# A two-layer hybrid decoder step: the causal masks of the attention as a select on GpSimd, and another order of emission

### Which function is being tuned?

```python
def window_attention(q, k_full, v_full, n_prefix_valid, sinks):
    ...
    dist = q_idx[:, :, None] - key_idx[:, None, :]
    allowed = (dist >= 0) & (dist <= WINDOW) & (key_idx[:, None, :] >= WINDOW - n_prefix_valid)
    scores = jnp.where(allowed[None, :, None, None, :, :], scores, -jnp.inf)
    ...
    p = jnp.exp(scores - m)
    denom = jnp.sum(p, axis=-1, keepdims=True) + jnp.exp(sink - m)
    out = jnp.einsum('bnkgqs,bnskd->bnqkgd', (p / denom).astype(v_full.dtype), vb)
```

### What does the change do?

The masking matmul stays only for the block of mask 2 (two blocks, whose mask depends on the core's role). For the other blocks GpSimd sets the forbidden entries of the exponentials to zero with `affine_select`, signals `sel`, and the PV matmuls wait for that. The constants of the order of emission are changed too.

```diff
--- before.py
+++ after.py
@@ -23,16 +23,16 @@
 NPASS = 8
 WGRP = [(0, 512), (512, 768), (768, 1280), (1280, 1792), (1792, 2304), (2304, 2816)]
 BLOCKED = 'blocked'
-LAG = 9
+LAG = 8
 UPLEAD = 1
 KT_AFTER = 'P5'
 LEAD = 3
-FRONTS = {'KE': 1, 'H2S': 1, 'OTA': 1, 'SC': 1, 'SU': 0, 'OO': 1, 'AT': 1, 'OTH': 1, 'QE': 0, 'PV': 0, 'OW': 1}
-PACE = {'P5': 1.4, 'P0': 1.09, 'NONE': 0.37, 'KP4': 0.71, 'SJ3': 0.85, 'SPV': 1.61, 'OO': 0.6, 'KLN': 1.74, 'KT': 1.15, 'SQK': 0.76, 'AT': 1.12, 'SJ1': 1.01, 'P3': 1.02, 'BG': 0.73, 'P1': 1.07, 'KM': 0.53, 'P2': 1.04, 'SEND': 1.39, 'KP3': 1.64, 'SA': 0.21, 'KSTATS': 0.43, 'H2S': 0.95, 'OTA': 1.17, 'KU': 0.87, 'CUM': 0.91}
-XEARLY = 5
+FRONTS = {'KE': 1, 'H2S': 0, 'OTA': 1, 'SC': 1, 'SU': 0, 'OO': 0, 'AT': 1, 'OTH': 2, 'QE': 0, 'PV': 0, 'OW': 1}
+PACE = {'P5': 1.4, 'P0': 0.87, 'NONE': 0.37, 'KP4': 1.19, 'SJ3': 0.87, 'SPV': 1.61, 'OO': 0.6, 'KLN': 1.72, 'KT': 1.15, 'SQK': 1.89, 'AT': 1.12, 'SJ1': 1.01, 'P3': 1.02, 'BG': 0.73, 'P1': 1.07, 'KM': 0, 'P2': 0.96, 'SEND': 1.41, 'KP3': 0.96, 'SA': 0, 'KSTATS': 0.67, 'H2S': 0.94, 'OTA': 1.17, 'KU': 0.48, 'CUM': 1.22, 'KE': 1.19, 'QT': 0.92}
+XEARLY = 3
 SCALE_AT, BLEND_AT = 'P5', 'BG'
 GROUPS = (3, 3, 5, 6, 5, 6, 5, 6, 6)
-CAST_RATE = (0, 1, 2, 2, 2, 1, 3, 3, 0)
+CAST_RATE = (0, 0, 2, 0, 2, 0, 1, 2, 0)
 CASTS = ([('in', 1, i) for i in range(6)] + [('o', 1, i) for i in range(2)]
          + [(w, 1, p) for p in range(NPASS) for w in ('up', 'dn')]
          + [('in', 2, i) for i in (3, 4, 1, 0, 2, 5)] + [('o', 2, i) for i in range(2)]
@@ -68,7 +68,7 @@
         return self
 
     matmul = transpose = activation = tensor_tensor = tensor_scalar = tensor_scalar_mul = step
-    tensor_scalar_add = tensor_copy = scalar_tensor_tensor = reciprocal = memset = step
+    tensor_scalar_add = affine_select = tensor_copy = scalar_tensor_tensor = reciprocal = memset = step
     dma_start = dma_start_transpose = then_inc = wait_ge = tensor_tensor_scan = step
 
 
@@ -278,7 +278,7 @@
                 if bi == 0:
                     ub = use('b2')
                     t['pv'].append(ub)
-                pend = dict(g=g, psi=psi, u=u, n=n, kp=kp, bi=bi, nb=nb, ub=ub)
+                pend = dict(g=g, psi=psi, u=u, n=n, kp=kp, bi=bi, nb=nb, ub=ub, mk=mk)
                 yield 0
         add('PV', t, **pend)
         yield 1
@@ -378,8 +378,8 @@
         if k > 0:
             add('LX', t, src=src, src2=stored.get(('x1', NM + t['i'])) if t['part'] == 3 else None)
 
-    rate_part = {0: 0.585, 1: 0.638, 3: 0.688, 4: 0.462}
-    rate_k, rate_s, rate_f = 1.009, 1.769, 2.061
+    rate_part = {0: 0.585, 1: 0.638, 3: 0.495, 4: 0.456}
+    rate_k, rate_s, rate_f = 0.971, 1.663, 2.028
     rate = [0.0]
 
     def mixer():
@@ -876,7 +876,7 @@
         o_kv, o_ck, o_ns, st_st, st_ld, vc_ld = sig('o_kv'), sig('o_ck'), sig('o_ns'), sigs('st_st', 3), sigs('st_ld', 3), sigs('vc_ld', 2)
         fb_full, fb_done = sig('fb_full'), sigs('fb_done', 2, 2)
         bb_full, bb_done = sig('bb_full'), sigs('bb_done', 3, 1)
-        pv_part, foi_done, spv_done = sig('pv_part'), sig('foi_done'), sig('spv_done')
+        pv_part, foi_done, spv_done, sel = sig('pv_part'), sig('foi_done'), sig('spv_done'), sig('sel')
         mb_full, mb_done, usq_done = sig('mb_full', 1), sigs('mb_done', 3, 3), sig('usq_done')
         wu_st, wd_st, w_cast = sigs('wu_st', 3), sigs('wd_st', 2), sigs('w_cast', 2)
         win_hw, wo_hw = sigs('win_hw', 6), sigs('wo_hw', 2)
@@ -1069,11 +1069,15 @@
                     if t['part'] == 3 and t['i'] == 0:
                         en.wait_ge(merged, 'm')
                     en.wait_ge(bb_done[psi], s['u'] - 1)
-                    e.matmul(BB[psi][:], lhsT=kT[kp][g][:], rhs=qT[t['par']][:], start=True, stop=False)
-                    e.matmul(BB[psi][:], lhsT=identb[:], rhs=bc(negm[:, s['mk'], :], 1, [128, 4, 128]), start=False, stop=True).then_inc(bb_full.h, bb_full.up((psi, s['u'])))
+                    ins = e.matmul(BB[psi][:], lhsT=kT[kp][g][:], rhs=qT[t['par']][:], start=True, stop=s['mk'] != 2)
+                    if s['mk'] == 2:
+                        ins = e.matmul(BB[psi][:], lhsT=identb[:], rhs=bc(negm[:, 2, :], 1, [128, 4, 128]), start=False, stop=True)
+                    ins.then_inc(bb_full.h, bb_full.up((psi, s['u'])))
                 elif kd_ == 'PV':
                     psi, kp, bi, nb = s['psi'], s['kp'], s['bi'], s['nb']
                     en.wait_ge(bb_done[psi], s['u'])
+                    if s['mk'] != 2:
+                        en.wait_ge(sel, s['n'])
                     en.wait_ge(vac_rdy, t['k'])
                     if bi == 0:
                         en.wait_ge(bb_done[2], s['ub'] - 1)
@@ -1872,6 +1876,13 @@
                         own(e.tensor_scalar(out=S[0][:], in0=S[0][:], scalar1=mB, scalar2=None, op0=ALU.mult))
                         en.wait_own()
                     e.tensor_copy(out=Sp[:], in_=S[0][:]).then_inc(sp_rdy.h, sp_rdy.up(t['k']))
+                elif kd_ == 'SC':
+                    psi = s['psi']
+                    if s['mk'] != 2:
+                        en.wait_ge(bb_done[psi], s['u'])
+                        sign = 1 if s['mk'] == 0 else -1
+                        e.affine_select(out=pT[psi][:], in_=pT[psi][:], pattern=[[0, 4], [sign, 128]], compare_op=ALU.is_ge, fill=0.0, base=0,
+                                        channel_multiplier=-sign).then_inc(sel.h, sel.up(s['n']))
                 elif kd_ == 'SF':
                     en.wait_ge(fb_done[t['kt'] % 2], t['kt'])
                     en.wait_ge(bb_done[0], t['ba'])
```

### What does the profiler show before the change?

The page is one execution under the profiler, slowest core; times in us unless marked ns, Lnnn a source line. Parts: engine busy times, 40 slices in busy tenths (PEclk is TensorE's granted clock), DMA queues, the critical chain, the costliest instruction groups (busy, mean ns, idle before and its releaser), DMA issues.

```text
span 2782.7 us, 53609 instructions; the slowest of 8 cores (2747.6 to 2782.7 us)
## 1 busy us (share of the span) xinstructions
PE 2501.9 (90%) x16249; PEld 1428.8 (51%) x16249; DVE 1515.7 (54%) x3176; ACT 1331.4 (48%) x3322; POOL 846.9 (30%) x1292
## 2 busy tenths in 40 slices
PE   2678897999999989999999999989898889999898
PEld 1345554565555545555555555545454445555454
DVE  0334444555655567555666554555465445567556
ACT  1555454555556533455555534454356555543312
POOL 2433232223334210334344302222243554420000
PEclk8799999999999999999999999999999889999999
DMA  9628787669677988589979762263225322245622
GB/s 143 104 95 137 154 191 190 167 166 194 149 152 134 196 191 244 158 195 183 178 156 189 191 222 72 99 185 138 91 100 170 119 84 77 57 122 167 200 98 95
DMA packets 268468, 414.15 MB, mean 149 GB/s; under 512 B 73264, under 2 KB 189152, under 8 KB 258400
## 3 DMA queue, kind: packets, MB, share of 16 engines
q1 hardware_dynamic: 170160, 334.44, 37.1%
q0 software_dynamic: 98032, 76.29, 22.9%
HBM read 396.65 MB, written 143.65 MB: 194 GB/s over the span
## 4 chain that ended last, share of the span: by engine, by line
PE 66%; DMA 10%; ACT 8%; issue 6%; DVE 5%; POOL 3%; SPq 1%; ACTq 0%; DVEq 0%; POOLq 0%
PE MB L1192 17%; PE MB L1200 17%; PE FB L972 13%; PE BB L1105 5%; DMA w_in_sb<-w_in 2%; PE FB L993 1%; PE FB L1017 1%; PE FB L1019 1%; DMA w_ub<-wu 1%; DMA wu<-w_up 1%; PE BB L977 1%; PE FB L1024 1%; POOL ft L1834 1%; ACT uT L1445 1%; DMA w_db<-wd 1%
## 5 line engine op out<-in xcount | busy, mean ns | idle before, releaser
L1192 PE MATMUL MB<-hTm,wu 128*128 128x384 bf16 (+4 forms) x4608 | 713.6, 300 | 53.2 <-DMA wu<-w_up 17.9
L1200 PE MATMUL MB<-wd,uT 128*128 128x512 bf16 (+1 forms) x2880 | 731.2, 383 | 21.6 <-DVE xacc L1684 10.1
L972 PE MATMUL FB<-w_in_sb,hT 128*128 128x512 bf16 (+1 forms) x2504 | 569.5, 372 | 53.5 <-DMA w_in_sb<-w_in 42.4
L1684 DVE SCALAR_TENSOR_TENSOR xacc<-MB,r2t,xacc 128x512 f32<-128x512 f32 (+1 forms) x720 | 531.5, 745 | 145.3 <-PE MB L1200 133.9
L1677 DVE TENSOR_TENSOR uT<-uT 128x384 bf16<-128x384 bf16 (+4 forms) x576 | 262.8, 458 | 611.0 <-ACT uT L1445 608.8
L1192 PEld LDWEIGHTS MB<-hTm,wu 128*128 128x128 bf16 x4608 | 423.7, 99 | 284.6 <-issue 79.8
L1445 ACT ACTIVATE uT<-MB 128x384 bf16<-128x384 f32 (+4 forms) x576 | 244.7, 427 | 518.8 <-PE MB L1192 516.8
L1200 PEld LDWEIGHTS MB<-wd,uT 128*128 128x128 bf16 (+1 forms) x2880 | 268.9, 100 | 289.6 <-issue 49.3
L972 PEld LDWEIGHTS FB<-w_in_sb,hT 128*128 128x128 bf16 x2504 | 244.2, 100 | 306.9 <-issue 83.3
L1225 ACT ACTIVATE ft<-FB,sstat 128x512 f32<-128x512 f32 x135 | 92.7, 687 | 244.0 <-PE FB L972 237.1
L1105 PE MATMUL BB<-w_o_sb,tq 128*128 128x512 bf16 x720 | 176.7, 391 | 3.2 <-ACT tq L1370 2.9
(11 more groups left out here) (210 smaller groups left out, 3467.8 us busy)
## 6 DMA issues: line engine op xcount, KB each, us to landing
wu<-w_ub SPq DMA_DIRECT2D x128, 512.0 KB, 5.1
wd<-w_db SPq DMA_DIRECT2D x64, 1024.0 KB, 6.8
X<-x SPq DMA_DIRECT2D x53, 512.0 KB, 5.4
xp<-X SPq DMA_DIRECT2D x45, 512.0 KB, 4.9
xacc<-xp SPq DMA_DIRECT2D x43, 512.0 KB, 5.9
x<-xacc SPq DMA_DIRECT2D x32, 512.0 KB, 5.5
w_ub<-w_up POOLq DMA_DIRECT2D x32, 512.0 KB, 16.7
w_db<-w_dn POOLq DMA_DIRECT2D x16, 1024.0 KB, 27.1
```

Source lines behind the costliest of these rows:

```text
L972: ins = e.matmul(FB[fb % 2][:, 0:c1 - c0], lhsT=hT[:, kc, :], rhs=w_in_sb[:, kc, c0:c1], start=(kc == 0), stop=(kc == 7))
L1192: ins = e.matmul(MB[m % 3][:, 0:ntok], lhsT=wu[:, kc, f0:f0 + 128], rhs=hTm[:, kc, s['c0']:s['c0'] + ntok], start=(kc == 0), stop=(kc == 7))
L1200: ins = e.matmul(MB[m % 3][0:np_, :], lhsT=uT[s['ui']][:, fc, s['off']:s['off'] + np_], rhs=wd[:, fc, half * 512:(half + 1) * 512], start= ...
L1684: e.scalar_tensor_tensor(out=xh, in0=MB[m % 3][0:np_, :], scalar=r2t[0:np_, t['g']:t['g'] + 1], in1=xh, op0=ALU.mult, op1=ALU.add).then_in ...
```

### How long did it take before?

| what | value |
|---|---|
| time, median of 3 runs (lowest, highest) | 2776.61 us (2773.87, 2812.44) |
| profiled execution: its time, span of its slowest core | 2783.8 us, 2782.7 us |
| spans of the eight cores | 2747.6 to 2782.7 us |
| busy: TensorE matmul / VectorE / ScalarE / GpSimd | 2501.9 / 1515.7 / 1331.4 / 846.9 us |
| chain that ended last: PE / DMA / ACT / issue / DVE / POOL | 66 / 10 / 8 / 6 / 5 / 3 % |

### Faster or slower?

About level: a run takes 0.45% more time than it did.

The changed kernel takes 2788.31 us (median of 12 runs, lowest 2785.86) against 2781.45 us of the kernel before: a ratio of 1.0045, 95% interval 1.0025 to 1.0064. It is slower, by about 12 us; 2753 us had been forecast. The ratios in this document compare only executions in which no die of the chip ran at a lower clock than the other, while the medians are over all executions, so the difference of the medians, 7 us, is smaller than the ratio says.

The account below looks back on a forecast made before the run. The prediction took TensorE to bound the kernel almost everywhere. From 2776.6 us it took off 35 us for masking matmuls and added 12 us for new waits, with the new order at zero: 2753 us, between 2715 and 2795 us.

Parts of the forecast that it names:

- What bounds the kernel: Whole kernel: TensorE is the bound almost everywhere, busy 2501.9 of 2782.7 us, with 66% of the chain of waits.
- The saving in the stream: TensorE's stream in the softmax blocks: 168 masking matmuls removed at 0.21 us each save 35 us.
- The duration of a select: GpSimd, 128x512 bf16: 1144 ns as for the nearest operation on the same tile, perhaps less with one source operand.
- The failed step: Between exponential and PV matmuls: a tile's last block, called tightest, has about 2.7 us, enough for a 1.1 us select.
- 12 us for new waits: TensorE before PV: selects add 12 us of waits, about half as much again as the 25.5 us for exponentials.
- The strongest way to the other side: GpSimd's in-order queue reaches selects late: half of 168 exposed by 1.14 us adds 96, 2837 us; slower by over 2%: 0.08.
- The second failed step: Block constants, pace and weight casts shift waits of MLP and projections: priced at zero, with most of the range for it.

### Why was the prediction wrong?

**The main cause.** The change swapped an instruction of 0.21 us that waits for nobody for one that stands in GpSimd's in-order queue, between ScalarE's exponential and TensorE's PV matmuls. In the changed kernel TensorE waits 49.2 us for the selects. When the selects stay in the queue but work on a spare tile, so that TensorE doesn't wait for them, the kernel takes 0.992 of the time of the kernel before instead of 1.0045. The rest of the loss is the new order of emission itself, the changed constants that say in which order the steps follow ("old order" is that of the kernel before): with the masking matmuls kept, it makes the kernel 0.79% or 22 us slower. So the sum, in shares of the time before, is: order +0.79% (22 us), masking matmuls out -1.16% (32 us), selects with their wait in +0.82% (23 us), together the +0.45% that was measured (each share is the step from one run to the next, so the sum is no check on them). The last two are each uncertain by about 0.3% or 8 us; taken against the kernel with the spare tile instead of the one with neither masks nor selects, the selects' wait is worth 1.3% or 35 us.

**What bounds the kernel: right as far as it went.** TensorE was called the bound, at 90% busy. But a saving there counts only where it doesn't wait for something else next. With the old order and no masks at all, TensorE was busy 39 us less and idle 37 us more, and the ratio was 0.9996 (0.9975 to 1.0016). With the new order the same removal gave 32 us. The same 168 matmuls were worth next to nothing or 32 us, by what came after them.

**The saving in the stream: right as busy time.** 168 x 0.21 = 35 us was forecast. With nothing but the masking matmuls taken out, TensorE's busy time fell by 39.1 us with the old order and by 36.0 us with the new one (2484.8 to 2448.8). The 38.9 us between the two kernels of the change are not the masks alone: the new order moved the busy time by itself, from 2501.9 to 2484.8 us with the masks kept. The page "TensorE: Matmul & The Clock Gate" of the Trainium skill (section "Step-by-step: what each phase is for") gives a back-to-back gap of 216 ns for 512 columns; the starts in the trace of the kernel before, 0.21 and 0.22 us apart around a masking matmul, agree. What failed was to book the 35 us of busy time as 35 us of kernel time.

**The duration of a select: too high.** 1.14 us was taken from a two-operand operation; the select took 0.64 us. This erred on the safe side and decided nothing.

**The failed step: "has about 2.7 us in which 1.1 us fits, even behind one other GpSimd operation of 1.3 us", and 12 us for new waits.** The prediction took the room between exponential and PV matmuls from the last block of one tile, called it the tightest, and set GpSimd's share of 30% beside it; it did not look at what stands ahead of each select in the queue. The block was not the tightest: in the trace of the kernel before, 42 of 170 blocks have less than 1.1 us of room and half of them less than 2.7 us, and the 21 waits of TensorE for an exponential were a sign of it. With the selects and the order of the kernel before, TensorE waited 139.5 us for selects, 50 times, up to 8.0 us, and the kernel took 4.5% longer. In one such wait, two operations of 1.26 us and one of 2.84 us stood ahead of the select, and the first had itself just waited for ScalarE. With the new order the longest wait was 12.7 us, behind a weight cast whose issue waited 8.79 us for an earlier transfer. The page "PSUM — Partial Sum Buffer" of the Trainium skill (section "Engine vs sequencer instructions") calls the queues of ScalarE, VectorE and GpSimd strict FIFOs; these rows show what that does to a short operation that is needed soon. With VectorE doing the same step at the same place the loss was 1.5% instead of 4.5%.

The 12 us look close when the whole change is compared: TensorE's waits before PV went from 50.2 to 60.3 us. That is luck. The new order had taken them down to 13.4 us, and the selects put 47 us on top.

The strongest way to the other side that the prediction named, half of the selects exposed by a whole duration (2837 us), was this mechanism. It had the place right and got the size wrong for both orders.

**The second failed step: the new order "put at zero".** It costs 22 us with masking matmuls, and it is what makes the selects bearable: with selects it turns a ratio of 1.0454 into 1.0045. With it only 14 of 170 blocks have less than 1.1 us of room. It cuts TensorE's waits before PV from 50.2 to 13.4 us where masks are matmuls, and pays with longer waits for tiles of the recurrence: for `KC` 13.5 to 23.7 us, for `kd` 7.7 to 22.0 us, for `tq` 1.5 to 13.8 us. The two parts of the change can't be added up one by one; 1.0454 and 1.0079 taken together would be slower than either, and the measured kernel is 1.0045.

**What stays open.** The kernel with selects that nobody waits for (0.992, two runs, another chip) is faster than the one without any select (0.9963). The traces show a difference, TensorE's wait until the MLP's input `hTm` is loaded (the kernel with neither masks nor selects first, then the one with the spare tile):

```profile
PE MB L1194 <- DMA hTm<-hp: 30.7, 5, 11.2
```

```profile
PE MB L1195 <- DMA hTm<-hp: 19.5, 4, 9.3
```

The changed kernel has 16.9 us there, and the masking matmuls with the new order 27.8. So with the new order this wait is 8 to 14 us shorter where selects are in GpSimd's queue, which may also be why the 49.2 us of waiting for selects cost less than their length. Whether the selects cause it, or the chip, wasn't tested. Which of the order's constants costs the 22 us wasn't tried.

### What carries over to other kernels?

Before a step moves to a half-idle engine, list what stands ahead of it in that engine's queue and what those instructions wait for, DMA issues too: the share of busy time says nothing about how soon the engine gets to it. A saving on the busiest engine is worth its length only if the next wait there doesn't end at the same moment as before; a run with the work simply left out shows this at once. And a change that comes with a new schedule is two changes: run each alone, since the schedule can both cost by itself and hide what the other costs.

### What did the runs show of the hardware?

The mean granted TensorE clock of every core lies between the two levels, 2.4 GHz (1.0) and 1.2 GHz. It was lowest in the kernel that waited most. The changed kernel has 0.959 to 0.966 on the eight cores, the one with the selects and the old order 0.939 to 0.945; in the latter's stretch from 2300 to 2400 us, with TensorE busy for 58.8 us of the 100, it was 0.82. TensorE's busy time for the same 16081 matmuls was 2500.2 us with the selects and the old order, 2463.0 us in the changed kernel and 2462.8 us with the old order and no masks at all. So some 37 us of the 122 us between the spans of the first two (2909.5 and 2787.1 us) are more busy time for the same matmuls, and the other 85 us are idle time: here the longer waits came with slower matmuls on top. Idle time in total doesn't decide it: with the masking matmuls and the new order TensorE was idle for 317.0 us, as long as with the old order and no masks (317.4), and the clock was 0.962 to 0.970 there and 0.959 to 0.964 here.

A select on GpSimd over 128x512 bf16 took 0.64 us and a product of the same size on VectorE 0.43 us, while a product of that size on GpSimd took 1.14 us.
